# Depthwise convolution: eight half taps move from VectorE's running sum to products for TensorE, and one to ScalarE

## The chip, the cores and the metric

One Trainium2 chip, eight cores, one launch. Every core runs the same program on its own 64 of the 512 positions (and on up to 128 earlier ones that its mixers need); the cores exchange nothing, and each streams all the weights from HBM for itself. The time is that of one execution on the device, in microseconds, of the slowest core. All arithmetic is fp32.

## What is computed

Two decoder layers, each: half-step SwiGLU, a token mixer, half-step SwiGLU, with RMSNorm before and after each part. Layer 0 mixes with a spatial gating unit (SGU), layer 1 with a convolution module. Only the latter is touched:

```python
def conv_mixer(h, w_pw1, w_dw, b_dw, ln_g, ln_b, w_pw2):
    a, gate = jnp.split(h @ w_pw1, 2, axis=-1)
    y = a * jax.nn.sigmoid(gate)
    y = causal_depthwise_conv(y, w_dw, width=31) + b_dw      # per channel, 1024 channels
    y = jax.nn.silu(layer_norm(y, ln_g, ln_b))               # over the 1024 channels
    return y @ w_pw2
```

## The kernel before

The program is six sublayers in a row (`SUBS`): FFN, SGU, FFN, FFN, convolution, FFN. Weights arrive in pieces of 1 MB through a ring of 18 buffers (`w_raw`); SyncE loads a piece as soon as TensorE has used the one 18 places before it. All the waits are written by hand: each engine executes its own list in order, and `Signal` objects count events on semaphores.

The convolution sublayer (q = 4) on one core:

- TensorE multiplies by `w_pw1` in two halves (L1168): half 0 gives channels 0 to 511, half 1 channels 512 to 1023. ScalarE takes the sigmoid of the gate (L585), VectorE multiplies (`gate_product`, L736), for the three bands of 32 positions `M`; TensorE transposes (L1215) and ScalarE copies the result to `conv_in` (L605), channels on partitions. A *side* is 512 channels, that is four tiles of 128 channels; a *half tap* below is one of the 31 taps on one side.
- The 62 half taps are divided into three kinds. **Own taps** (`own_taps`, L976): VectorE itself adds weight times shifted input to `conv_y`, four instructions of 128x64, one for each tile. **VectorE products** (`tap_products`, L994): one instruction of 128x256 writes the product of all four tiles to a slot of `tap_dve`. **ScalarE products** (`scaled_taps`, L645): four instructions of 128x64 write to a slot of `tap_act`. TensorE adds both kinds of product, in the order `SUM_ORDER` (the two kinds interleaved evenly), by multiplying with the identity into a PSUM bank (`add_taps`, L1309, two matmul records for each half tap).
- There are 8 slots for each of the two engines. A product that reuses a slot waits until TensorE has added the one before it (`tap_added`).
- `summed(side)` (L964) is VectorE adding the PSUM bank to its own sum `conv_y`; below it is called "sum 0" and "sum 1". It waits for the side's last added tap.
- LayerNorm over channels: TensorE sums channels by a matmul with ones (`channel_sums`, L1323): "near mean" of side 0 after sum 0; VectorE subtracts it from `conv_y` (L929, L932); ScalarE squares (L667, L671); TensorE sums the squares. After sum 1 come the mean, the variance, the root (ScalarE L673), the reciprocal, the scaling, and Silu into `z_fm` (L677). Then TensorE multiplies by `w_pw2` (L1240), "the out product", and the last FFN follows (L1176).

TensorE's list from side 0's taps on, which sets the order around the change:

```python
add_taps(0, 0, 2)
turn(("turn", q, 1, M))
add_taps(0, 2, TAPS)
channel_sums("near mean")        # waits for sum 0
add_taps(1, 0, 12)
channel_sums("squares 0")
add_taps(1, 12, TAPS)
channel_sums("mean")             # waits for sum 1
channel_sums("squares 1")
out_chunks(q, nothing)
```

So all of side 1's products are added behind sum 0. `own_taps(side, first, last)` deals the side's VectorE products out evenly between its own taps: after the n-th of `count` own taps, products up to `(n + 1) * products // count` have been issued.

Of the kernel before, what the change touches and what calls it, by code (L numbers as in the profile page):

```python
# [23 lines left out]
TAPS = 31  # L24
# [16 lines left out]
M, L = (0, 1, 2), (1, 2)  # L41
# [48 lines left out]
def is_wide(phase):  # L90
    return phase[1] == 0 or (phase[0] == "in" and phase[1] == 1 and phase[2] < 2)
# [56 lines left out]

B_REACHES = 0

DVE_TAPS = (range(0, 5), range(0, 4))
ACT_TAPS = (range(5, 13), range(4, 16))
OWN_TAPS = (range(13, TAPS), range(16, TAPS))
DVE_DEALT, ACT_DEALT, OWN_DEALT = ([(side, j) for side in range(2) for j in taps[side]] for taps in (DVE_TAPS, ACT_TAPS, OWN_TAPS))
TAP_SLOTS = 8
SIDE = KT // 2
# [3 lines left out]
def sum_order(side):  # L160

    def share(taps):
        return [((n + 1) / len(taps), (side, j)) for n, j in enumerate(taps)]

    return [tap for _, tap in sorted(share(DVE_TAPS[side]) + share(ACT_TAPS[side]))]

# [31 lines left out]
def build_trunk(nc, x_in, params, spatial, causal, sgu_gain_shift, sgu_bias, weights, out):  # L198
    with ExitStack() as ctx:
# [92 lines left out]
        def col(c):  # L292
            return slice(c, c + 1)
# [15 lines left out]
        def sums(phase, unit):  # L309
            return bank[BANK_OF[phase, unit]]  # L310
# [21 lines left out]
        def pre_column(phase, unit):  # L332

            if is_wide(phase):
                return 1 if unit == "B" else 0
            pos = units_of(phase).index(unit)
            return 2 + pos if phase[1] == 1 else pos
# [212 lines left out]
        def _(act):  # L550
# [86 lines left out]
            def scaled_taps(first, last):  # L637

                for n in range(first, last):
                    side, j = ACT_DEALT[n]  # L640
                    if n >= TAP_SLOTS:
                        act.wait_ge(*tap_added.at(ACT_DEALT[n - TAP_SLOTS]))
                    for k in range(SIDE):
                        tile = SIDE * side + k
                        ins = act.activation(tap_act[:, n % TAP_SLOTS, k, :], conv_in[:, tile, CONV_AT + j:CONV_AT + j + OWN], ACT.Copy,  # L645
                                             scale=dw[:, tile, j:j + 1])
                    ins.then_inc(act_tap.now((side, j)), 1)

            def convolution():
# [12 lines left out]
                copy_turn(("turn", 4, 1, M))  # L662
                scaled_taps(done, len(ACT_TAPS[0]))
                act.wait_ge(*turn_copied.at(("turn", 4, 1, M)))
                scaled_taps(len(ACT_TAPS[0]), len(ACT_DEALT) - 3)
                act.wait_ge(*conv_dve.at(("near", 0)))
# [44 lines left out]
        def _(dve):  # L711
# [6 lines left out]
            def gate_product(phase, unit):  # L718

                _, q, n = phase  # L720
                i = gated_units.index((phase, unit))
                scalar_col = col(pre_column(phase, unit))
                if is_wide(phase):
                    rows = slice(0, P)
                    wide = HALF // 2 if (phase, unit) == (("in", 0, 5), "B") else HALF
                    to = h_b[:, n % 2, 0:wide] if unit == "B" else h_a[:, n % 2, int(unit[1])]
                    if n >= 2:
                        dve.wait_ge(*turn_done.at(("turn", 0, n - 2, unit[0])))
                else:
                    rows = slice(0, P if is_kind(q, "conv") else BAND * len(SUBS[q][SUPERS][n][0]))  # L730
                    wide = HALF // 2 if is_kind(q, "conv") else HALF
                    to = h[rows, banded.index((phase, unit)) % 6, 0:wide]
                    if h_turn_before(phase, unit) is not None:
                        dve.wait_ge(*turn_done.at(h_turn_before(phase, unit)))
                dve.wait_ge(*func_done.at((phase, unit)))
                dve.scalar_tensor_tensor(out=to, in0=sums(phase, unit)[rows, wide:2 * wide], scalar=pre_inv[rows, scalar_col],  # L736
                                         in1=gate[rows, i % 2, 0:wide], op0=ALU.mult, op1=ALU.mult).then_inc(made.now((phase, unit)), 1)
# [170 lines left out]
            def convolution():  # L908

                for band in M:  # L910
                    gate_product(("in", 4, 0), band)
                dve.wait_ge(par_loaded, 16)
                dve.wait_ge(*turn_copied.at(("turn", 4, 0, M)))
                own_taps(0, 0, 8)
                gate_product(("in", 4, 1), M[0])
                own_taps(0, 8, 10)
                gate_product(("in", 4, 1), M[1])
                own_taps(0, 10, 12)
                gate_product(("in", 4, 1), M[2])
                own_taps(0, 12, len(OWN_TAPS[0]))  # L920
                dve.wait_ge(*turn_copied.at(("turn", 4, 1, M)))
                own_taps(1, 0, 6)
                summed(0)
                own_taps(1, 6, 9)
                dve.wait_ge(*channels_summed.at("near mean"))
                dve.tensor_scalar(near_mean[:], channel_bank()[:, 0:OWN], 1.0 / (SIDE * P), None, ALU.mult).then_inc(conv_dve.now("near mean"), 1)
                own_taps(1, 9, 10)
                dve.wait_ge(*conv_dve.at("near mean"))
                dve.tensor_tensor(side_of(0), side_of(0), on_tiles(near_mean[:]), ALU.subtract).then_inc(conv_dve.now(("near", 0)), 1)  # L929
                own_taps(1, 10, len(OWN_TAPS[1]))  # L930
                dve.wait_ge(*own_tap.at((OWN_DEALT[-1], SIDE - 1)))
                dve.tensor_tensor(side_of(1), side_of(1), on_tiles(near_mean[:]), ALU.subtract).then_inc(conv_dve.now(("near", 1)), 1)  # L932
                summed(1)
                dve.wait_ge(*channels_summed.at("mean"))
                dve.tensor_scalar(ln_mean[:], channel_bank()[:, OWN:2 * OWN], 1.0 / D_MODEL, None, ALU.mult).then_inc(conv_dve.now("mean"), 1)
                dve.wait_ge(*conv_dve.at("mean"))
                dve.tensor_tensor(ln_inv[:], ln_mean[:], ln_mean[:], ALU.mult).then_inc(conv_dve.now("mean squared"), 1)
                dve.wait_ge(*conv_dve.at("mean squared"))
                dve.wait_ge(*channels_summed.at("squares 1"))
                dve.scalar_tensor_tensor(out=ln_root[:], in0=square_sums(), scalar=1.0 / D_MODEL, in1=ln_inv[:],  # L940
                                         op0=ALU.mult, op1=ALU.subtract).then_inc(conv_dve.now("variance"), 1)
                for side in range(2):
                    dve.tensor_tensor(side_of(side), side_of(side), on_tiles(ln_mean[:]), ALU.subtract).then_inc(conv_dve.now(("centred", side)), 1)
                dve.wait_ge(*rooted.at(("conv",)))
                dve.reciprocal(ln_inv[:], ln_root[:]).then_inc(conv_dve.now("inv"), 1)
                dve.wait_ge(*conv_dve.at("inv"))
                for side in range(2):
                    dve.tensor_tensor(side_of(side), side_of(side), on_tiles(ln_inv[:]), ALU.mult).then_inc(conv_dve.now(("scaled", side)), 1)
# [7 lines left out]
            def summed(side):  # L956

                dve.wait_ge(*tap_added.at(SUM_ORDER[side][-1]))
                if side == 0:
                    dve.wait_ge(*own_tap.at(((0, OWN_TAPS[0][-1]), SIDE - 1)))  # L960
                else:
# [4 lines left out]
            def own_taps(side, first, last):  # L966

                count, products = len(OWN_TAPS[side]), len(DVE_TAPS[side])
                for n in range(first, last):
                    j = OWN_TAPS[side][n]  # L970
                    for k in range(SIDE):
                        tile = SIDE * side + k
                        if n:
                            dve.wait_ge(*own_tap.at(((side, OWN_TAPS[side][n - 1]), k)))
                        before = conv_y[:, tile] if n else dw_b[:, tile].broadcast_to([P, OWN])
                        dve.scalar_tensor_tensor(out=conv_y[:, tile], in0=conv_in[:, tile, CONV_AT + j:CONV_AT + j + OWN],  # L976
                                                 scalar=dw[:, tile, j:j + 1], in1=before, op0=ALU.mult,
                                                 op1=ALU.add).then_inc(own_tap.now(((side, j), k)), 1)
                    tap_products(side, n * products // count, (n + 1) * products // count)
# [7 lines left out]
            def tap_products(side, first, last):  # L987

                for n in range(first, last):
                    j = DVE_TAPS[side][n]  # L990
                    i = DVE_DEALT.index((side, j))
# [581 lines left out]
```

## Time and profile before

| what | us |
|---|---|
| three runs | 623.5, 625.28, 649.83 (median 625.28) |
| profiled execution | 624.48 |
| its span on the slowest core (core 6), first to last instruction | 622.7 |
| spans of all eight cores | 618.1 to 622.7 |
| TensorE busy | 590.8 (95%) |
| VectorE, ScalarE busy | 109.8 (18%), 104.1 (17%) |

The page puts every instruction on one time axis that starts with the core's first instruction. A view by time lists instructions of one engine in order, merged when they are of the same form (`x12` is twelve of them); in square brackets stands how long the engine was idle before the row and who released it. The lines named L976 and so on are those of the kernel printed above. PEclk is the clock granted to TensorE as a share of full speed: 1.00 is 2.4 GHz and 0.50 is 1.2 GHz.

### The profile page before, as it was taken

How to read it: one execution, taken by the hardware profiler on the slowest of the kernel's cores; microseconds unless marked ns; L12 is line 12 of the kernel's file. 1: busy time of each engine (PE TensorE's matmuls, PEld its weight loads, DVE VectorE, ACT ScalarE, POOL GpSimd, SP SyncE). 2: the span in 40 equal slices, each digit the busy share in tenths (PEclk: the TensorE clock that was granted, in tenths of full speed). 3: DMA queues.
4: the chain of work that ended last, by engine and by line, in shares of the span. 5: the costliest groups of instructions: out<-in, count | busy, mean ns of one | idle time of the engine just before them, and what ended most of it. 6: DMA issues, size and time to landing. Idle time of an engine off the chain costs nothing.

```text
span 622.7 us, 11487 instructions; the slowest of 8 cores (618.1 to 622.7 us)
## 1 busy us (share of the span) xinstructions
PE 590.8 (95%) x5165; PEld 259.9 (42%) x5165; DVE 109.8 (18%) x353; ACT 104.1 (17%) x242; POOL 38.6 (6%) x72
## 2 busy tenths in 40 slices
PE   4999999999999999999999999999999987779995
PEld 1334343343344433354532355432355556423253
DVE  0000000000005203404100003100002398220002
ACT  1201011020001102111101111101110375311010
POOL 1300010000003100003000001100001200020000
PEclk9999999999999999999999999999999997789999
DMA  8999699999527195799999999999999999679992
GB/s 219 329 336 335 186 256 341 339 336 352 185 90 233 66 300 213 243 303 323 338 338 339 338 314 334 338 337 332 338 331 332 332 329 342 213 272 302 330 341 60
DMA packets 29457, 179.20 MB, mean 288 GB/s; under 512 B 6624, under 2 KB 7008, under 8 KB 8032
## 3 DMA queue, kind: packets, MB, share of 16 engines
q1 hardware_dynamic: 29264, 178.41, 86.2%
q8 instruction: 41, 0.67, 0.5%
q10 hardware_dynamic: 144, 0.05, 0.0%
q14 instruction: 8, 0.07, 0.0%
HBM read 178.19 MB, written 0.26 MB: 287 GB/s over the span
## 4 chain that ended last, share of the span: by engine, by line
PE 91%; DVE 5%; DMA 1%; ACT 1%; issue 1%; SPq 0%; DVEq 0%
PE bank L1176 30%; PE bank L1240 17%; PE bank L1069 17%; PE bank L1088 10%; PE bank L1054 9%; DVE conv_y L976 3%; PE bank L1168 2%; PE bank L1309 1%; DMA w_raw<-weights 1%; PE bank L1224 1%; PE bank L1323 1%; PE bank L1272 1%; PE bank L1291 0%; PE bank L1104 0%; ACT y L634 0%
## 5 line engine op out<-in xcount | busy, mean ns | idle before, releaser
L1176 PE MATMUL bank<-w_raw,xs 128*32 128x512 f32 x1600 | 192.3, 597 | 3.0 <-DVE xs L835 1.5
L1069 PE MATMUL bank<-w_raw,xs 128*128 128x512 f32 x240 | 111.6, 614 | 8.7 <-DMA w_raw<-weights 8.7
L1176 PEld LDWEIGHTS bank<-w_raw,xs 128*32 128x32 f32 x1600 | 61.8, 110 | 113.3 <-issue 113.1
L1240 PE MATMUL bank<-w_raw,h_fm 128*32 128x256 f32 x1408 | 81.1, 380 | 0.3 <-issue 0.3
L1069 PEld LDWEIGHTS bank<-w_raw,xs 128*128 128x128 f32 x240 | 45.0, 195 | 68.7 <-issue 63.9
L1088 PE MATMUL bank<-w_raw,h_fm 128*64 128x512 f32 (+1 forms) x176 | 59.8, 602 | 0.1
L1240 PEld LDWEIGHTS bank<-w_raw,h_fm 128*32 128x32 f32 x1408 | 46.4, 110 | 31.2 <-issue 3.3
L1054 PE MATMUL bank<-w_raw,xs 128*64 128x512 f32 (+1 forms) x256 | 54.8, 571 | 0.0
L585 ACT ACTIVATE gate<-bank,pre_inv 128x256 f32<-128x256 f32 (+2 forms) x47 | 21.5, 458 | 173.2 <-PE bank L1176 89.8
L527 POOL TENSOR_TENSOR sq<-x_fm 128x256 f32<-128x256 f32 (+2 forms) x13 | 12.5, 964 | 441.5 <-DVE x_fm L832 326.3
L736 DVE SCALAR_TENSOR_TENSOR h<-bank,pre_inv,gate 128x256 f32<-128x256 f32 (+2 forms) x30 | 13.6, 455 | 138.4 <-ACT gate L585 138.4
L1088 PEld LDWEIGHTS bank<-w_raw,h_fm 128*64 128x64 f32 (+1 forms) x176 | 21.6, 163 | 36.1 <-issue 36.1
L1054 PEld LDWEIGHTS bank<-w_raw,xs 128*64 128x64 f32 x256 | 17.0, 136 | 35.5 <-issue 34.6
L976 DVE SCALAR_TENSOR_TENSOR conv_y<-conv_in,par,conv_y 128x64 f32<-128x64 f32 x124 | 25.4, 272 | 0.0
L1168 PE MATMUL bank<-w_raw,xs 128*32 128x256 f32 x384 | 21.7, 380 | 0.4 <-DVE xs L835 0.4
L1240 PE MATMUL bank<-w_raw,g_fm 128*32 128x256 f32 x384 | 21.4, 380 | 0.3 <-ACT g_fm L600 0.3
L645 ACT ACTIVATE tap_act<-conv_in,par 128x64 f32<-128x64 f32 x80 | 19.9, 336 | 4.7 <-PE bank L1309 4.6
L756 DVE BATCH_NORM_STATS2 y_stats<-bank 128x6 f32<-128x256 f32 x13 | 5.5, 420 | 82.3 <-PE bank L1240 82.3
L512 POOL TENSOR_TENSOR sq<-sq 128x128 f32<-128x128 f32 (+7 forms) x42 | 19.1, 454 | 3.3
L736 DVE SCALAR_TENSOR_TENSOR h_a<-bank,pre_inv,gate 128x256 f32<-128x256 f32 x11 | 5.3, 484 | 76.1 <-ACT gate L585 76.1
L1168 PEld LDWEIGHTS bank<-w_raw,xs 128*32 128x32 f32 x384 | 12.4, 110 | 7.8 <-issue 0.8
L1240 PEld LDWEIGHTS bank<-w_raw,g_fm 128*32 128x32 f32 x384 | 12.1, 110 | 8.5 <-ACT g_fm L600 0.6
(136 smaller groups left out, 252.8 us busy)
## 6 DMA issues: line engine op xcount, KB each, us to landing
w_raw<-weights SPq DMA_DIRECT2D x167, 1024.0 KB, 22.4
w_raw<-weights SPq DMA_DIRECT2D x4, 256.0 KB, 8.6
x_fm<-x_in SPq DMA_DIRECT2D x2, 192.0 KB, 4.3
x_fm<-x_in SPq DMA_DIRECT2D x1, 384.0 KB, 12.0
mix_a<-spatial SPq DMA_DIRECT2D x1, 384.0 KB, 24.8
sgu_gain<-sgu_gain_shift SPq DMA_DIRECT2D x4, 64.0 KB, 3.3
sgu_shift<-sgu_gain_shift SPq DMA_DIRECT2D x4, 64.0 KB, 3.1
out<-x_fm SPq DMA_DIRECT2D x2, 128.0 KB, 2.6
```

What stands on the lines that cost most here:

```text
L512: pool.tensor_tensor(sq[:, 0:n, at], sq[:, 0:n, at], sq[:, n:2 * n, at], ALU.add).then_inc(squared.now(signal + (word,)), 1)
L527: pool.tensor_tensor(sq[:, :, at], x_fm[:, :, at], x_fm[:, :, at], ALU.mult).then_inc(squared.now((q, unit, "eight")), 1)
L585: act.activation(gate[rows, i % 2, 0:wide], src[rows, 0:wide], func, scale=scale).then_inc(func_done.now((phase, unit)), 1)
L645: ins = act.activation(tap_act[:, n % TAP_SLOTS, k, :], conv_in[:, tile, CONV_AT + j:CONV_AT + j + OWN], ACT.Copy, scale=dw[:, tile, j:j + 1])
L736: dve.scalar_tensor_tensor(out=to, in0=sums(phase, unit)[rows, wide:2 * wide], scalar=pre_inv[rows, scalar_col], in1=gate[rows, i % 2, 0:w ...
L976: dve.scalar_tensor_tensor(out=conv_y[:, tile], in0=conv_in[:, tile, CONV_AT + j:CONV_AT + j + OWN], scalar=dw[:, tile, j:j + 1], in1=befo ...
L1054: ins = pe.matmul(to, xs[:, k, B_TOKENS], rhs, start=(k == 0), stop=(k == KT - 1))
L1069: ins = pe.matmul(sums(phase, unit)[:], xs[:, k, A_TOKENS], raw(piece)[:, j * WIDE:(j + 1) * WIDE], start=(k == 0), stop=(k == KT - 1))
L1088: ins = pe.matmul(to, h_fm[:, kt, A_TOKENS if side == "A" else B_TOKENS], raw(piece)[:, at:at + WIDE], start=(kt == 0), stop=(kt == FT - 1))
L1168: ins = pe.matmul(to, xs[:, k, tokens(band)], rhs, start=(k == 0), stop=(k == KT - 1))
L1176: ins = pe.matmul(sums(phase, band)[strip(g), :], xs[:, k, tokens(band)], raw(piece)[:, j * WIDE:(j + 1) * WIDE], start=(k == 0), stop=(k ...
L1240: ins = pe.matmul(sums(phase, band)[strip(g), 0:Y_WIDE], out_operand(q, kt, band), raw(piece)[:, at:at + Y_WIDE], start=(kt == 0), stop=(k ...
```

## The change

The three kinds of half taps are dealt differently:

| | side 0 before | side 0 after | side 1 before | side 1 after | both before | both after |
|---|---|---|---|---|---|---|
| VectorE products | 5 | 8 | 4 | 9 | 9 | 17 |
| ScalarE products | 8 | 8 | 12 | 13 | 20 | 21 |
| own taps | 18 | 15 | 15 | 9 | 33 | 24 |
| added by TensorE | 13 | 16 | 16 | 22 | 29 | 38 |

Nine own taps go: eight become VectorE products, one a ScalarE product. The places in VectorE's list at which the gate products, sum 0 and the near mean stand among the own taps are moved to fit.

```diff
-DVE_TAPS = (range(0, 5), range(0, 4))
-ACT_TAPS = (range(5, 13), range(4, 16))
-OWN_TAPS = (range(13, TAPS), range(16, TAPS))
+DVE_TAPS = (range(0, 8), range(0, 9))
+ACT_TAPS = (range(8, 16), range(9, 22))
+OWN_TAPS = (range(16, TAPS), range(22, TAPS))
...
-                own_taps(0, 0, 8)
+                own_taps(0, 0, 6)
                 gate_product(("in", 4, 1), M[0])
+                own_taps(0, 6, 8)
+                gate_product(("in", 4, 1), M[1])
                 own_taps(0, 8, 10)
-                gate_product(("in", 4, 1), M[1])
-                own_taps(0, 10, 12)
                 gate_product(("in", 4, 1), M[2])
-                own_taps(0, 12, len(OWN_TAPS[0]))
+                own_taps(0, 10, len(OWN_TAPS[0]))
                 dve.wait_ge(*turn_copied.at(("turn", 4, 1, M)))
-                own_taps(1, 0, 6)
+                own_taps(1, 0, 2)
                 summed(0)
-                own_taps(1, 6, 9)
+                own_taps(1, 2, 4)
                 dve.wait_ge(*channels_summed.at("near mean"))
...
-                own_taps(1, 9, 10)
+                own_taps(1, 4, 5)
                 dve.wait_ge(*conv_dve.at("near mean"))
...
-                own_taps(1, 10, len(OWN_TAPS[1]))
+                own_taps(1, 5, len(OWN_TAPS[1]))
```

Nothing else is changed: the slots stay 8 for each engine, and TensorE's and ScalarE's lists are written in the same lines as before, with the new counts.

## Rows read from the trace of the kernel before

**Rows 1.** The page's first line.

```profile
span 622.7 us, 11487 instructions; the slowest of 8 cores (618.1 to 622.7 us)
```

**Rows 2.** Span and mean granted clock of one more core.

```profile
core 2: 618.1 us, clock 0.985
```

**Rows 3.** Chain that ended last, core 6: start us, us, what.

```profile
518.04 0.35 DVE conv_y L964
...
520.46 7.10 PE bank L1309 x24
```

**Rows 4.** VectorE by time, core 6: start us, us, instructions, idle before.

```profile
497.14 2.43 DVE L976 SCALAR_TENSOR_TENSOR conv_y<-conv_in,par,conv_y 128x64 f32<-128x64 f32 x12
499.49 0.42 DVE L994 TENSOR_TENSOR tap_dve<-conv_in,par 128x256 f32<-128x256 f32 x1
499.83 3.22 DVE L976 SCALAR_TENSOR_TENSOR conv_y<-conv_in,par,conv_y 128x64 f32<-128x64 f32 x16
...
517.97 0.41 DVE L964 TENSOR_TENSOR conv_y<-bank,conv_y 128x256 f32<-128x256 f32 x1
...
530.23 0.42 DVE L964 TENSOR_TENSOR conv_y<-bank,conv_y 128x256 f32<-128x256 f32 x1 [2.99 <-PE bank L1309]
```

**Rows 5.** ScalarE by time, core 6.

```profile
508.44 8.69 ACT L645 ACTIVATE tap_act<-conv_in,par 128x64 f32<-128x64 f32 x36
521.46 1.06 ACT L645 ACTIVATE tap_act<-conv_in,par 128x64 f32<-128x64 f32 x4 [4.33 <-PE bank L1309]
```

**Rows 6.** TensorE by time, core 6, convolution.

```profile
507.69 0.33 PE L1215 MATMUL bank<-ident,h 128*128 128x128 f32 x1 [1.83 <-DVE h L736]
507.85 1.03 PE L1309 MATMUL bank<-tap_act,ident 128*128 128x256 f32 x4
...
518.52 1.94 PE L1323 MATMUL bank<-conv_y,ones 128*128 128x64 f32 x8 [4.33 <-DVE conv_y L964]
...
522.07 1.06 PE L1309 MATMUL bank<-tap_dve,ident 128*128 128x256 f32 x2
522.92 2.06 PE L1309 MATMUL bank<-tap_act,ident 128*128 128x256 f32 x6
...
526.97 0.59 PE L1309 MATMUL bank<-tap_act,ident 128*128 128x256 f32 x2
527.40 1.00 PE L1323 MATMUL bank<-conv_sq,ones 128*128 128x64 f32 x8
```

**Rows 7.** Core 6: busy us by engine, granted clock, DMA share, GB/s.

```profile
518.50:524.10 5.60, 5.58 (x17) 4.88 (x18) 5.60 (x28) 2.40 (x10) 0.00 (x0) 0.50 0.99 325
524.20:530.20 6.00, 5.99 (x32) 5.04 (x30) 3.03 (x15) 3.12 (x9) 0.00 (x0) 1.00 0.99 352
534.40:541.10 6.70, 5.54 (x52) 2.56 (x56) 0.57 (x2) 4.37 (x10) 0.00 (x0) 0.50 0.65 248
548.10:551.40 3.30, 2.87 (x16) 0.91 (x20) 0.33 (x1) 0.00 (x0) 1.83 (x4) 0.50 0.88 293
```

**Rows 8.** TensorE by time, core 6, out product and first up-projection.

```profile
535.56 9.87 PE L1240 MATMUL bank<-w_raw,z_fm 128*32 128x256 f32 x128 [2.86 <-ACT z_fm L677]
...
548.53 3.33 PE L1176 MATMUL bank<-w_raw,xs 128*32 128x512 f32 x16 [1.48 <-issue]
```

**Rows 9.** The same two on core 2.

```profile
532.78 9.48 PE L1240 MATMUL bank<-w_raw,z_fm 128*32 128x256 f32 x128 [2.86 <-ACT z_fm L677]
...
545.37 1.92 PE L1176 MATMUL bank<-w_raw,xs 128*32 128x512 f32 x16 [1.48 <-issue]
```

**Rows 10.** Core 0: TensorE after a short pause, then the stretch's clock.

```profile
506.97 0.44 PE L1215 MATMUL bank<-ident,h 128*128 128x128 f32 x1 [1.84 <-DVE h L736]
```

**Rows 11.** Core 0, columns as in rows 7.

```profile
507.10:510.40 3.30, 3.30 (x9) 2.67 (x10) 3.30 (x18) 2.96 (x12) 0.00 (x0) 0.50 1.04 348
```

**Rows 12.** Core 6, weights after the convolution, columns as in rows 7.

```profile
536.00:545.00 9.00, 9.00 (x124) 4.56 (x120) 0.83 (x3) 2.78 (x6) 0.00 (x0) 0.71 0.31 127
558.00:561.00 3.00, 3.00 (x48) 1.23 (x44) 0.17 (x1) 1.52 (x2) 0.00 (x0) 1.00 0.27 33
```

## The prediction, made before the change was run

> **What bounds the kernel now.** I read the page's head first, for the span and the slowest core [rows 1], then the spans of the others (core 2 is through at 618.1 with the same work [rows 2]), then the chain of waits through the convolution, then each engine by time there. The reader is to see that the chain changes hands once. Up to sum 0 it lies on VectorE, which works without a pause from its first own tap to sum 0 at 517.97 [rows 3, 4]; TensorE stands idle for 4.33 us ahead of the near mean [rows 6], and ScalarE ends with a wait of 4.33 us for a free slot [rows 5]. From the near mean on the chain lies on TensorE: it adds sixteen half taps behind one another, and VectorE has been waiting 2.99 us when sum 1 can start at 530.23 [rows 3, 4]. So own taps are dear ahead of sum 0, and added taps are dear behind it. The change makes the first fewer (on both sides) and the second more (22 for 16). What follows sum 1 is fixed: 5.33 us to the out product [rows 8].
>
> A second thing to see is the clock. Behind its idle 4.33 us TensorE works at 0.50 (1.2 GHz) until 524.1 and at 1.00 afterwards [rows 7]; the out product begins at 0.50 again, and the next up-projection too [rows 7, 8].
>
> **VectorE up to sum 0.** Prices: twelve own instructions take from 497.14 to 499.49, so 0.196 each and 0.785 for a half tap of four; a product takes from 499.49 to 499.83, 0.34 [rows 4]. Ahead of sum 0 stood 18 own taps and 5 products of side 0, and 6 own taps and 1 product of side 1. After: 15 and 8, and 2 and 2. That is seven own taps less and four products more: 7 x 0.785 - 4 x 0.34 = 4.1 us. The three gate products are in both. Sum 0 comes at 517.97 - 4.1 = 513.8, if TensorE has added side 0 by then.
>
> **TensorE on side 0.** It has two half taps added before the transposes and 14 (formerly 11) behind them. At 0.43 us each (526.97 to 527.40 [rows 6]) that is 6.0 us. Before, they began at 507.85 [rows 6]; now the last gate product has 10 own taps and 5 products of side 0 ahead of it, not 12 and 3, so the transpose comes 2 x 0.785 - 2 x 0.34 = 0.9 earlier, and the last tap is added at about 513.0. This is hidden behind VectorE with 0.8 us to spare. On core 0 a stretch of 3.3 us here ran at 0.50 behind a pause of 1.84 us [rows 10, 11]; that would cost 1.65, and the cover of 0.8 would be gone: sum 0 0.8 later. The pause itself becomes 0.9 shorter, so I take nothing and keep 0.8 for the range.
>
> **TensorE behind sum 0.** The near mean follows sum 0 by 0.55 as before (517.97 to 518.52 [rows 4, 6]), so at 514.4. From there to sum 1 it took 530.23 - 518.52 = 11.7 us. Six more half taps add 6 x 0.43 = 2.6. Against that, 5.6 us of this stretch ran at half clock [rows 7] (a tap 0.85, 522.07 to 522.92, where 526.97 to 527.40 is 0.43 [rows 6]), which costs 2.8. TensorE's pause ahead of the near mean shrinks from 4.33 us to 514.4 - 513.0 = 1.4, which is under the 1.83 after which core 6 went on at full speed (the next four records took 1.03, as much as two take at 0.50, 1.06 [rows 6]); so I take full clock. Then 11.7 + 2.6 - 2.8 = 11.5, and sum 1 comes at 525.9, 4.3 us earlier. If the clock falls after all, the 2.8 come back: the gain is 1.5.
>
> **Who supplies those 22 taps.** VectorE, behind sum 0: 7 own taps (5.5), 7 products (2.4), sum, mean and two subtractions (at most 0.41 each, [rows 4]) end at 523.4, so 2.5 us ahead of sum 1. ScalarE pays one more half tap, 8.69 / 9 = 0.97 [rows 5]. It starts side 1 0.9 earlier, has made its first nine half taps of that stretch at 516.2, squares, and is through at about 521.5; TensorE wants the last of them at 525. New waits: VectorE's 17 products share 8 slots, so nine of them wait for TensorE (none did before). Eight reuse slots of side 0, added by 513.0 at the latest; VectorE reaches the first at 512, for a slot emptied ahead of the transposes (507.69 before the change [rows 6]), and the last at 521. The ninth wants side 1's first product to be added (about 516) and comes at 522. Behind these waits stand own taps and side 1's subtraction, and sum 1 behind that; the cover is over 5 us. ScalarE's wait for a slot of side 1 is tight (516.2 against 516.0) but has 3 us behind it. All of this is costed at nothing.
>
> **The out product.** It is 9.87 us on core 6, of which 5.6 at half clock (535.56 to 541.1 [rows 7, 8]). The pause ahead of it (2.86) stays, so the clock falls there as before; when it comes back may change. In the stretches at half clock it came back 5.6 us (near mean), 5.6 (out product) and 2.9 (up-projection) after the products had begun [rows 7, 8]. So the out product will see between 2.9 and 5.6, a saving of 1.35 to nothing; no row shows a longer one. I take the middle, 0.7. The first sixteen products of the up-projection took 3.33 on core 6 and 1.92 on core 2 [rows 8, 9], so there are 1.4 to be saved or nothing; as the slowest core sets the time, and a saving must reach every slow one, I take nothing and keep the 1.4 for the range.
>
> The Trainium skill (TensorE: Matmul & The Clock Gate, Part 1: The HAM clock gate) says that the gate's monitor runs freely and is not reset when a kernel starts, so that the place of the change varies from run to run. By it no saving could be counted on here, and the sum would be 620.2. The out product of core 2, 9.48 beside core 6's 9.87 [rows 8, 9], agrees that the place varies.
>
> **The sum.** The profiled execution took 624.5, 1.8 more than its span; the median of the runs is 0.8 above it, the lowest 1.0 below. 624.5 - 4.3 - 0.7 = 619.5.
>
> **Rivals.** (1) The out product saves nothing: 624.5 - 4.3 = 620.2. For it: its pause is the same 2.86, and two of the three stretches at half clock lasted the same 5.6 [rows 7]. Against it: on core 2 the product took 0.39 less, for the same work behind the same pause [rows 8, 9]. (2) The clock falls before the near mean all the same. For it: core 0 fell behind 1.84 us [rows 10, 11], and 1.4 is not far off; against it: core 6 did not behind 1.83. 624.5 - 1.5 = 623.0. (3) The gain is given back as a wait for weights, for the DMA engines are nearly full at 0.99 through the convolution [rows 7]. Against it: from 536 to 545 they are busy 0.31 and from 558 to 561 0.27 [rows 12], so 6.2 + 2.2 = 8.4 us stand idle because the ring is full; a last FFN that starts 5 us earlier uses that up first. If the weights decide anyway, 624.5. The same time holds if the nine half taps were hidden in some other way, that is, if the change doesn't shorten VectorE's path. (4) Slower: TensorE becomes the bound at half clock. All of the 11.5 us behind sum 0 at 1.2 GHz would take 23.0, sum 1 would come at 514.4 + 23.0 = 537.4, 7.2 late: 631.7. It decides from 2 x 4.3 = 8.6 us at half clock on; the longest such stretch with products was 5.6 [rows 7].
>
> **Chances.** Forecast (619.5, from 617.4 with the full 1.35 and 1.4) 0.46; (1) 0.25; (2) 0.18; (3) 0.07; (4) 0.04. The range goes from 617.4, less the 0.9 by which runs lie off the profiled one, 616.5, to case (2) with some of core 0's 0.8: 623.5. It leaves out (3) and (4). A change under 2% (12.5 us, about what a measurement of this kernel can tell from none) is all that the cases hold: none reaches 612.0 below or 637 above. Faster by more 0.01, within 0.97, slower 0.02.
>
> **What would show it.** Sum 0 near 513.8 and own taps 96 instructions, not 132; TensorE's pause ahead of the near mean under 2 us and PEclk 1.00 behind it; 22 taps at 0.43; VectorE still waiting 2 to 3 us for sum 1; sum 1 near 525.9; the out product 9.2 or less; no TensorE wait for weights behind 545. Wrong it would be if PEclk shows 0.50 behind 514, if VectorE or ScalarE stops for a slot ahead of sum 1, or if the up-projections wait for DMA.

## The result: the stage is 5 us shorter, the time on record is not

The changed kernel took 629.34 us (median of six runs, 628.58 to 631.52); the kernel before took 623.5 to 703.5 in the six runs on record beside it (median 630.17). The ratio on record to the kernel before is 1.0067, 95% interval 1.0042 to 1.0092. The forecast was 619.5, with a range up to 623.5. It was wrong: the time lies above the range, and it moved the other way.

The profiled execution took 629.3. The spans of its cores, with their mean granted clock, show where to look:

```profile
core 0: 614.1 us, clock 0.995
core 1: 615.5 us, clock 0.989
core 2: 627.3 us, clock 0.968
core 3: 627.5 us, clock 0.971
core 4: 626.9 us, clock 0.971
core 5: 626.4 us, clock 0.971
core 6: 613.9 us, clock 0.993
core 7: 615.8 us, clock 0.990
```

Four cores (613.9 to 615.8) are shorter than any core of the kernel before (618.1 to 622.7 [rows 1]), and four (626.4 to 627.5) longer than any, always two neighbours together: 2 and 3, 4 and 5. Such a couple of cores (0 and 1, 2 and 3, 4 and 5, 6 and 7) is called a pair below, and cores 0 to 3 and 4 to 7 are the two dies. The clock column separates the short from the long. I take the slowest core, 3, first through the convolution. VectorE by time:

```profile
495.28 0.87 DVE L976 SCALAR_TENSOR_TENSOR conv_y<-conv_in,par 128x64 f32<-128x64 f32 x4 [1.92 <-ACT conv_in L605]
...
512.73 0.44 DVE L964 TENSOR_TENSOR conv_y<-bank,conv_y 128x256 f32<-128x256 f32 x1
...
524.87 0.42 DVE L964 TENSOR_TENSOR conv_y<-bank,conv_y 128x256 f32<-128x256 f32 x1 [3.07 <-PE bank L1309]
```

From the first own tap to sum 0 are now 17.45 us, and to sum 1 29.59 us. Before, on core 6, the first own tap stood at 496.35:

```profile
496.35 0.87 DVE L976 SCALAR_TENSOR_TENSOR conv_y<-conv_in,par 128x64 f32<-128x64 f32 x4 [1.92 <-ACT conv_in L605]
```

so these were 21.62 and 33.88 us [rows 4]. The view of TensorE on core 3 answers to [rows 6, 8]:

```profile
511.51 0.59 PE L1309 MATMUL bank<-tap_act,ident 128*128 128x256 f32 x2
513.31 1.08 PE L1323 MATMUL bank<-conv_y,ones 128*128 128x64 f32 x8 [1.21 <-DVE conv_y L964]
...
530.21 8.80 PE L1240 MATMUL bank<-w_raw,z_fm 128*32 128x256 f32 x128 [2.86 <-ACT z_fm L677]
...
542.11 1.92 PE L1176 MATMUL bank<-w_raw,xs 128*32 128x512 f32 x16 [1.48 <-issue]
```

The pause ahead of the near mean is 1.21 us and no longer 4.33, the near mean takes 1.08 where it took 1.94, the out product 8.80 where it took 9.87, and the first up-projection 1.92 where it took 3.33. The last FFN thus starts 46.8 us after the first own tap (542.11 - 495.28), 5.3 earlier than the 52.2 of before (548.53 [rows 8] - 496.35). Now the stretches of core 3 with their granted clock, columns as in [rows 7]:

```profile
513.30:525.00 11.70, 11.52 (x60) 10.05 (x60) 8.63 (x39) 8.29 (x30) 0.00 (x0) 1.00 0.98 337
530.30:534.30 4.00, 4.00 (x48) 2.11 (x52) 0.00 (x0) 3.13 (x7) 0.00 (x0) 0.59 0.87 320
542.10:545.70 3.60, 3.59 (x40) 1.17 (x40) 0.16 (x1) 0.73 (x2) 1.40 (x4) 1.00 0.93 284
547.80:622.00 74.20, 72.78 (x718) 27.76 (x717) 5.23 (x16) 8.35 (x15) 1.25 (x4) 0.81 0.70 233
```

and the last of them on core 0:

```profile
547.80:609.00 61.20, 59.40 (x717) 24.82 (x706) 5.45 (x16) 8.34 (x15) 0.83 (x3) 1.00 0.82 279
```

The same 717 or 718 matmul records take 72.8 us of TensorE on core 3 and 59.4 on core 0. On core 3 a third clock level, 0.81, lies on the last FFN from 546.4 us to its end; 59.4 / 0.81 is 73. That costs some 13 us, more than the stage gained, and the slowest core sets the time. All six runs of the changed kernel had one or two such pairs of cores, 11 pairs of 24. The ratio on record sets three of these runs, in which a pair at 0.81 did not count as a disturbance, against runs of before whose times (623.5 to 625.75) are those of runs without one; so it doesn't tell what the change does.

### The profile page after: what moved, and what is told of

The parts are those of the page before. It is cut to its first block, busy times and chain, and to the rows that moved or that the text cites. A ratio compares the mean times of both kernels' runs of the same rounds, so it can differ in the third digit from the quotient of the medians.

```text
span 627.5 us, 11499 instructions; the slowest of 8 cores (613.9 to 627.5 us)
## 1 busy us (share of the span) xinstructions
PE 600.8 (96%) x5183; PEld 262.5 (42%) x5183; DVE 105.4 (17%) x325; ACT 104.9 (17%) x246; POOL 38.5 (6%) x72
## 4 chain that ended last, share of the span: by engine, by line
PE 92%; DVE 4%; DMA 1%; ACT 1%; issue 1%; SPq 0%; DVEq 0%
PE bank L1176 31%; PE bank L1240 18%; PE bank L1069 17%; PE bank L1088 10%; PE bank L1054 9%; DVE conv_y L976 2%; PE bank L1168 2%; PE bank L1309 2%; DMA w_raw<-weights 1%; PE bank L1224 1%; PE bank L1272 1%; PE bank L1323 1%; DVE tap_dve L994 0%; PE bank L1291 0%; PE bank L1104 0%
## 5 line engine op out<-in xcount | busy, mean ns | idle before, releaser
L1176 PE MATMUL bank<-w_raw,xs 128*32 128x512 f32 x1600 | 199.1, 614 | 3.0 <-DVE xs L835 1.5
L1240 PE MATMUL bank<-w_raw,h_fm 128*32 128x256 f32 x1408 | 84.2, 394 | 0.0
L1240 PEld LDWEIGHTS bank<-w_raw,h_fm 128*32 128x32 f32 x1408 | 46.8, 113 | 33.4 <-issue 2.2
L976 DVE SCALAR_TENSOR_TENSOR conv_y<-conv_in,par,conv_y 128x64 f32<-128x64 f32 x88 | 18.9, 297 | 0.0
L610 ACT ACTIVATE h_fm<-bank 128x512 f32<-128x512 f32 (+3 forms) x15 | 7.3, 484 | 50.3 <-PE bank L1224 50.3
```

Of the source, the lines that this page charges most:

```text
L1176: ins = pe.matmul(sums(phase, band)[strip(g), :], xs[:, k, tokens(band)], raw(piece)[:, j * WIDE:(j + 1) * WIDE], start=(k == 0), stop=(k ...
L1240: ins = pe.matmul(sums(phase, band)[strip(g), 0:Y_WIDE], out_operand(q, kt, band), raw(piece)[:, at:at + Y_WIDE], start=(kt == 0), stop=(k ...
```

## Experiments

The question was whether the change brings the level 0.81 on. Three theories stood when the first runs were made. A: it comes when both cores of a pair start the last FFN at full clock (before, most started it at 0.50 [rows 7, 8]). B: it comes from the denser taps, some time later. C: it comes from any rise out of a pause into dense work. Later two more: D, it falls on a pair by chance, whatever the version; E, the change makes it more frequent.

The measure is taken from the cores: in each run, a pair whose two mean clocks are 0.978 or less is counted as a pair at 0.81, and the spans of all other cores are pooled ("free cores"); within each version the two kinds of cores lie 0.013 or more apart in mean clock.

The first four versions:

```diff
# a_pause: after, VectorE's output(q), ahead of new_x(q, bands[0])
+                        if q == 4:
+                            for i in range(8):
+                                dve.tensor_tensor(tap_dve[:, i], conv_in[:, 0:SIDE, 0:OWN], conv_in[:, SIDE:KT, 0:OWN], ALU.mult)
# the other three: TensorE
+            def keep_warm(n):
+                for _ in range(n):
+                    pe.matmul(turn_bank(("taps", 1))[:, SIDE * OWN:2 * SIDE * OWN], ident[:], tap_act[:, 0].rearrange("p k n -> p (k n)"),
+                              start=True, stop=True)
# a_warm: after, with keep_warm(6) behind channel_sums("squares 1"), keep_warm(2) and keep_warm(3) around turn_back(4, bands[0])
# b_warm: before, with the last two;  a_tail: after, with the first alone
```

They were run first on a chip on which the kernel before itself took 653.67 us and all its pairs were below 0.978. There none of the theories could be told apart. What was expected:

> The changed kernel with eight idle VectorE instructions (8 x 0.34 = 2.7 us) put ahead of the last new x of the convolution, so that TensorE's pause before the last FFN grows and the FFN should start at 0.50, as it did on seven of eight cores before the change. Theory A (the level 0.81 comes when both cores of a pair start the last FFN at full clock): no core shows 0.81, spans of about 614.5 + 2.7 + 1.5 = 619, time near 620. Theory B (it comes from the denser taps of the convolution, some us later): pairs still fall to 0.81, slowest span about 627 + 4 = 631. Theory C (any rise out of a pause into dense work): still 0.81, as B.

> The changed kernel with idle TensorE products (identity times a tap, result not used): 6 in the pause behind sum 1, 2 and 3 in the pauses between the out product and the last FFN; each 0.43 us, so that the clock should stay at 1.00 from the taps on. Theory A: 0.81 in as many pairs as in the changed kernel or in more, slowest span 625 to 627. Theory B: the same. Theory C: no 0.81, every core near 614 - 1.7 = 612, time near 614.

> The kernel before, taps untouched, with 2 and 3 idle TensorE products in the pauses between the out product and the last FFN, so that the FFN starts at 1.00 and not at 0.50. Theory A: pairs fall to 0.81 here too, slowest span about 622.7 - 1.4 + 13 = 634. Theory B: no 0.81, about 621 (time 623). Theory C: as A, or nothing, since the pause is only half filled.

> The changed kernel with the 6 idle products behind sum 1 alone: the out product runs at 1.00 all through (7.05 us instead of 8.8), the pause before the last FFN stays. Theory A: 0.81 where the FFN starts at full clock on both cores of a pair; if the pause now lets the clock fall, no 0.81 and spans of 614 to 616. Theory B: 0.81 in about half of the pairs, slowest 625 to 627. Theory C: 0.81 as in the changed kernel, since the last pause is the same.

Measured beside before's 653.67: a_pause 654.32, a_warm 648.07, b_warm 654.83, a_tail 648.65, no interval for any; so no difference between them is shown. What the runs did show is the level itself, long before the convolution, in the last input products of the SGU and behind them. Core 4 of a_tail, a busy stretch and those behind it:

```profile
243.00:257.00 14.00, 14.00 (x166) 5.30 (x162) 5.89 (x14) 2.19 (x3) 0.00 (x0) 1.00 0.62 207
257.30:272.40 15.10, 14.94 (x156) 6.35 (x152) 2.49 (x6) 3.81 (x6) 0.00 (x0) 0.81 0.88 276
272.60:277.90 5.30, 5.30 (x108) 3.06 (x100) 0.00 (x0) 0.25 (x1) 0.00 (x0) 1.00 1.03 303
278.10:293.10 15.00, 15.00 (x230) 7.50 (x222) 3.90 (x14) 1.47 (x4) 1.88 (x4) 0.81 1.00 342
```

So on this chip 0.81 needs no tap of the convolution and no pause before it (14.00 of 14.00 us busy at 1.00 in front of the first). That speaks against B and C as the only causes.

Three of them (not a_tail), with the changed kernel unaltered, then ran on another chip, together with 27 runs of before, whose median was 633.39.

> The changed kernel as it is, beside the three others of this group. On a chip on which the kernel before shows the level 0.81 nowhere: 0.81 in the last FFN on one to three pairs of cores, spans near 627 there and near 614 elsewhere, slower than before by 0.5 to 1%. On a chip on which the kernel before shows 0.81 as well: no second fall to explain, so faster than before by the 4 to 8 us that the stage itself gained.

> The changed kernel with 2.7 us of idle VectorE work ahead of the last new x, on a chip on which the kernel before shows no 0.81. Theory A (full-clock start of the last FFN on both cores of a pair): no 0.81, spans near 619, time near 620. Theory B (denser taps): 0.81 stays, slowest span near 631. Theory C (rise out of a pause): as B.

> The kernel before with 2 and 3 idle TensorE products between the out product and the last FFN, on a chip on which the kernel before shows no 0.81. Theory A: 0.81 appears in the last FFN, slowest span near 634. Theory B: none, 621. Theory C: 0.81 or nothing.

> The changed kernel with idle TensorE products in all pauses from sum 1 to the last FFN, on a chip on which the kernel before shows no 0.81. Theory A and B: 0.81 in pairs, slowest span 625 to 627. Theory C: none, every core near 612, time near 614. On a chip that shows 0.81 in all versions: faster than the changed kernel by 1.7 (the out product's stretch at 0.50).

Then a third group, with 17 runs of before (median 634.4), on the chance of 0.81, on two terms of the forecast's sum, and on a better version:

```diff
# b_fill: before, TensorE
                 add_taps(0, 2, TAPS)
+                wait_turn_bank(("taps", 1))
+                for _ in range(9):
+                    pe.matmul(turn_bank(("taps", 1))[:, SIDE * OWN:2 * SIDE * OWN].rearrange("p (k n) -> p k n", n=OWN), ident[:],
+                              conv_in[:, 0:SIDE, BEFORE:MID], start=True, stop=True)
                 channel_sums("near mean")
# side0: after, with side 1's taps and its list on VectorE as before
+DVE_TAPS = (range(0, 8), range(0, 4))
+ACT_TAPS = (range(8, 16), range(4, 16))
+OWN_TAPS = (range(16, TAPS), range(16, TAPS))
# best: a_warm with
+DVE_TAPS = (range(0, 8), range(0, 7))
+ACT_TAPS = (range(8, 16), range(7, 20))
+OWN_TAPS = (range(16, TAPS), range(20, TAPS))
+                own_taps(1, 2, 5)
...
+                own_taps(1, 5, 6)
...
+                own_taps(1, 6, len(OWN_TAPS[1]))
```

after_d is the changed kernel once more.

> The changed kernel once more, for the share of pairs at 0.81. Theory D (0.81 falls on a pair of cores by chance, whatever the version): a share of pairs like that of the kernel before in the same group, 10 to 30%, and cores outside such pairs 5 to 6 us shorter than before (615 beside 620.5). Theory E (the change brings 0.81 on): at least twice the share of before.

> The kernel before, no tap moved, with 9 idle TensorE products (3.9 us) in its pause ahead of the near mean. It tests the clock's term alone: if the 0.50 behind that pause costs 2.8 us, cores outside 0.81 pairs come at 620.6 - 2.8 = 617.8, and the near mean and the taps behind it run at 1.00. If the gain of the change comes from VectorE's shorter list alone, they stay at 620.6.

> One part alone: side 0 as in the change (8 VectorE products, 15 own taps), side 1 as before. Sum 0 comes 3 x 0.785 - 3 x 0.34 = 1.3 earlier, TensorE's pause ahead of the near mean stays near 4 us and the clock falls as before: 619.3 outside 0.81 pairs. If each side carries its part of the 5.5 us by its number of own taps, 3 of 9: 618.8; if side 0 carries it all, 615.

> The change with two of side 1's VectorE products given back to own taps (TensorE 2 x 0.43 less, VectorE 2 x 0.445 more, of its 3 us of waiting) and with the idle products of the version that fills the pauses from sum 1 to the last FFN. Theory D: outside 0.81 pairs about 1 us under that version's 613.2, so 612; pairs at 0.81 near 623.5; ahead of the kernel before in like runs by 1.3%.

What these two groups gave (spans in us; "runs without" are the times of runs in which no pair was at 0.81):

| group, version | pairs at 0.81 | free cores, median | cores in such pairs, median | runs without | ratio to before |
|---|---|---|---|---|---|
| 2 before | 21 of 108 | 620.65 | 631.85 | 12: 623.12 to 626.34 | |
| 2 after_c | 3 of 28 | 615.15 | 626.30 | 4: 618.3 to 620.76 | 0.9919 (0.9878 to 0.9961) |
| 2 a_pause_c | 7 of 44 | 618.60 | 630.00 | 5: 621.42 to 624.38 | 0.9974 (0.9945 to 1.0003) |
| 2 b_warm_c | 9 of 40 | 619.40 | 630.85 | 3: 622.36 to 623.96 | 0.9974 (0.9942 to 1.0005) |
| 2 a_warm_c | 11 of 40 | 613.15 | 624.40 | 1: 615.73 | none given |
| 3 before | 23 of 68 | 619.95 | 632.55 | 2: 623.54, 623.63 | |
| 3 after_d | 8 of 24 | 614.95 | 626.55 | 1: 620.63 | none given |
| 3 b_fill | 6 of 24 | 617.00 | 630.10 | 1: 621.18 | none given |
| 3 side0 | 11 of 28 | 618.60 | 658.05 | 1: 622.24 | none given |
| 3 best | 12 of 48 | 611.30 | 623.00 | 2: 613.86, 614.73 | 0.9851 (0.9809 to 0.9893) |

**The level 0.81.** The kernel before has it too: 44 of 176 pairs, 25%; the changed kernel 11 of 52, 21%, in the same two groups. Theory E asked for twice the share of before and fell short in both (11% beside 19%, 33% beside 34%). With its first six runs the changed kernel comes to 22 of 76, 29%; the clocks of the runs of before beside those six are not on record. So D fits and E has no support, but counts of this size don't exclude a smaller effect of the version. B falls because before, with the old taps, has as many. A falls with b_warm_c and a_pause_c. In the first the last FFN starts at full clock on all eight cores of the profiled run, here on core 6:

```profile
547.83 1.92 PE L1176 MATMUL bank<-w_raw,xs 128*32 128x512 f32 x16 [0.18 <-issue]
```

and the share is 9 of 40, beside 21 of 108 for the kernel before, which started it so on one core of its first profile and on five in that of before_p. In the second it starts behind a pause of 3.84 us and at 0.50, again on all eight, here on core 7:

```profile
545.49 3.54 PE L1179 MATMUL bank<-w_raw,xs 128*32 128x512 f32 x16 [3.84 <-issue]
```

and the share is still 7 of 44.

C is not settled by these groups. In a_warm_c and best the pauses from the near mean to the last FFN's start are filled to 1.2 us or less, and they still have 11 of 40 and 12 of 48 pairs at 0.81. But a pause of 1.53 us ahead of that FFN's second band was left in them, and in the profile of best the level began 4.3 us behind that band's start (548.7 on core 4):

```profile
544.40 3.64 PE L1176 MATMUL bank<-w_raw,xs 128*32 128x512 f32 x32 [1.53 <-DVE xs L835]
```

Four profiles caught the level on a chip on which only some pairs have it: those of the changed kernel, after_d, a_warm_c and best. On each of their twelve cores at the level it began 4.1 to 4.9 us behind the first product that follows a pause of about 1.5 us: with the changed kernel the pause ahead of the first band (1.48), with the idle products, which fill that one, the pause ahead of the second (1.53). The other twenty cores had the same pauses and no such level, so the pause alone doesn't set it off.

By medians the price of the level is 11 to 13 us between the free cores and the others in every version of these groups but side0. It is not the whole price: 24 of the 111 pairs in the two groups lost 27 us or more against the free cores' median (12 of 44 in the kernel before, 1 of 11 in the changed one), up to 119 us at a mean clock of 0.81 over the whole run. No profile caught such a run; a mean of 0.81 means that the level lay on nearly all of it and not on the last FFN alone.

**The last pause.** best_full fills that pause too, and before_p is the kernel before once more, for a profile that has caught the level:

```diff
# best_full: best, TensorE, the part of the last FFN ahead of its second band
+                        if q == LAST:
+                            keep_warm(3)
```

> The version with filled pauses and two products given back, with 3 idle TensorE products more in the last pause that is left, 1.53 us ahead of the last FFN's second band. Theory C (0.81 comes out of a pause into dense work): no pair at 0.81 in the last FFN, all cores near 611. Theory D (chance, whatever the version): a share of pairs like that of before in the same group, free cores within 0.5 us of 611.3.

> The kernel before, unaltered, for a profile of an execution in which a pair is at 0.81. Theory D: the stretch lies in the last FFN, as in the changed kernel, and lasts to its end. Theory B or E: it lies elsewhere, or nothing is caught.

They met a chip on which the level hardly occurs. The nine runs of before beside them had it on 2 of 36 pairs, both in one run, of 739.63 us; the other eight took 623.17 to 624.81, free cores at 619.60. before_p took 622.48 and caught no such pair. best_full had none of 20, took 613.47 to 615.24 (median 614.56), free cores at 610.75, ratio 0.9845 (0.983 to 0.986). 0 of 20 beside 2 of 36 doesn't tell C from D. So best and best_full ran side by side once more, as best_e and best_full_e:

> The better version once more, as the measure of this chip: it has a pause of TensorE of some 1.5 us ahead of the last FFN's second band, the only one over 1.3 us from the near mean to the last FFN's end. Theory C (0.81 follows a rise out of a pause into dense work) and theory D (by chance on a pair, whatever the version) both expect pairs at 0.81 here in about the share of the kernel before on the same chip, 19 to 34% on two chips and 6% on a third, and free cores at 610 to 612 us, ratio 0.985. If before has fewer than one pair in ten here, the two can't be told apart.

> The same with the pause ahead of the second band filled, so no pause of TensorE over 1.3 us is left ahead of the place where the level began in the profiles. Theory C: no pair at 0.81 (0 or 1 of some 40), whatever the version beside it has. Theory D: the share of the version beside it, so 8 to 14 of 40 on a chip on which that has 20 to 35%. Both: free cores at 610.5 to 611.5 us, ratio 0.984 to 0.985 from runs without the level.

This chip was like the first: before took 658.61 us (eleven runs) with no pair above 0.978, best_e 650.01 with a ratio of 0.9854 (0.9807 to 0.99), best_full_e 655.53 with 0.9881 (0.9821 to 0.994; of four of its six runs, the other two took 688.53 and 692.83). The share can't be compared where every pair has the level, but the profiles answer the question for this chip. TensorE of core 0 of best_full_e, with the longest pause from the near mean on (0.61), and the filled one (a wait of 0.23 left):

```profile
534.65 1.08 PE L1323 MATMUL bank<-conv_y,ones 128*128 128x64 f32 x8 [0.61 <-DVE conv_y L964]
...
561.01 1.92 PE L1176 MATMUL bank<-w_raw,xs 128*32 128x512 f32 x16 [0.18 <-issue]
...
564.92 1.46 PE L1329 MATMUL bank<-tap_act,ident 128*128 128x256 f32 x6
566.62 3.64 PE L1176 MATMUL bank<-w_raw,xs 128*32 128x512 f32 x32 [0.23 <-DVE xs L835]
```

and its stretches with their clock:

```profile
528.60:561.00 32.40, 30.81 (x258) 23.89 (x257) 21.72 (x90) 21.60 (x72) 0.47 (x1) 1.00 0.46 151
561.00:575.00 14.00, 13.75 (x144) 5.65 (x148) 2.09 (x6) 2.76 (x5) 3.30 (x8) 1.00 0.87 283
575.30:590.10 14.80, 14.80 (x116) 4.65 (x112) 0.48 (x1) 1.07 (x2) 0.00 (x0) 0.81 1.00 308
590.30:594.20 3.90, 3.90 (x40) 1.12 (x35) 0.48 (x1) 0.47 (x1) 0.00 (x0) 1.00 1.00 323
```

The convolution and 14 us of the last FFN run at 1.00, from the near mean on without a pause over 0.61 us; then the level comes for 15 us. On core 0 of best_e, where that pause is not filled, it comes at nearly the same place:

```profile
566.25 3.64 PE L1176 MATMUL bank<-w_raw,xs 128*32 128x512 f32 x32 [1.53 <-DVE xs L835]
```

```profile
570.00:575.00 5.00, 5.00 (x51) 1.78 (x47) 0.65 (x2) 2.02 (x3) 0.00 (x0) 1.00 0.84 300
575.30:590.10 14.80, 14.80 (x116) 4.59 (x112) 0.48 (x1) 1.07 (x2) 0.00 (x0) 0.82 1.01 319
```

C falls as the cause on this chip: no rise out of a pause stands ahead of the level, and the pause doesn't move it. On a chip on which a quarter of the pairs have it, the version without the last pause never ran.

**The terms of the sum.** b_fill moves no tap and only keeps TensorE at work ahead of the near mean. Its idle products, the near mean, and then VectorE's two sums, on core 0:

```profile
513.18 4.05 PE L1477 MATMUL bank<-conv_in,ident 128*128 128x256 f32 x18
517.41 1.08 PE L1323 MATMUL bank<-conv_y,ones 128*128 128x64 f32 x8 [0.18 <-DVE conv_y L964]
...
523.16 0.70 PE L1309 MATMUL bank<-tap_dve,ident 128*128 128x256 f32 x2 [0.30 <-DVE tap_dve L994]
```

```profile
516.86 0.40 DVE L964 TENSOR_TENSOR conv_y<-bank,conv_y 128x256 f32<-128x256 f32 x1
...
527.02 0.42 DVE L964 TENSOR_TENSOR conv_y<-bank,conv_y 128x256 f32<-128x256 f32 x1 [0.89 <-PE bank L1309]
```

From the near mean to sum 1 are 9.6 us on every core (here 527.02 - 517.41) instead of core 6's 11.7, so here full clock alone brought 2.1. It could not bring the 2.8 of the sum: with before's list on VectorE, TensorE has caught up with it and waits for a product (0.30 at 523.16), and VectorE's own wait has shrunk from 2.99 to 0.89. Free cores are 2.95 faster (619.95 to 617.00); that is more than 2.1, as five cores of this profile also ran the last FFN's first products at full clock (core 0 did not: 3.29). side0 moves three own taps of side 0 and leaves the pause, on core 4:

```profile
516.80 1.94 PE L1323 MATMUL bank<-conv_y,ones 128*128 128x64 f32 x8 [4.02 <-DVE conv_y L964]
```

The clock falls as before (1.94 here; on four of the eight cores it fell only behind the near mean, which took 1.08 there), and the free cores gain 1.35 (619.95 to 618.60) where 1.3 was expected. So side 0's taps bring 1.3, and the larger part hangs on side 1, whose fewer own taps ahead of sum 0 shorten the pause until the clock holds.

**A better version.** best takes two VectorE products of side 1 back and fills the pauses. On core 4 VectorE sums at

```profile
511.86 0.43 DVE L964 TENSOR_TENSOR conv_y<-bank,conv_y 128x256 f32<-128x256 f32 x1
523.25 0.42 DVE L964 TENSOR_TENSOR conv_y<-bank,conv_y 128x256 f32<-128x256 f32 x1 [1.09 <-PE bank L1309]
```

with 1.09 us of waiting left of 3.07, and the out product takes

```profile
528.59 7.11 PE L1240 MATMUL bank<-w_raw,z_fm 128*32 128x256 f32 x128 [0.21 <-ACT z_fm L677]
```

instead of 8.80. Free cores come at 611.30, 8.65 faster than before and 3.65 faster than the change; the ratio is 0.9851, its interval clear of 1, though it rests on two runs of each version without the level. best_full's 0.9845, on another chip and from five runs beside eight, is as good; the last pause is worth no more than the intervals' width, so best is the version to keep. The change itself has 5.0 to 5.5 of this; the idle products add 2.0 in their group (615.15 to 613.15), and the two products given back about 1, by a comparison across two chips. On the chip with the level everywhere it keeps its lead (0.9854).

## Why the prediction was wrong

**VectorE up to sum 0: right.** 4.1 us less was forecast. From the first own tap to sum 0 were 21.62 us before (496.35 to 517.97) and are 17.45 now: 4.17.

**TensorE on side 0: right.** Its last tap starts at 511.51 and VectorE's sum 0 at 512.73; hidden, as said. The early fall of core 0 [rows 11] is gone.

**TensorE behind sum 0: right.** Pause 1.21 (forecast 1.4), full clock (1.00 from 513.3 to 525.0), near mean to sum 1 11.56 us on each of the eight cores (11.5), sum 1 4.29 earlier relative to the first own tap (33.88 to 29.59; 4.3). The 2.1 of b_fill doesn't speak against the 2.8: it holds for a list in which TensorE waits for VectorE, and in the change it doesn't wait between the near mean and its last tap.

**Suppliers: right.** VectorE waits 3.07 us for sum 1 (2.5 was forecast); neither VectorE nor ScalarE stops for a slot ahead of it.

**The out product and the up-projection: too low.** The out product gained 1.07 on core 3 (0.7 forecast, 1.35 the bound). The 1.4 of the up-projection, which I set to nothing, came in full there: 1.92, not 3.33. Core 1 got neither (9.91 and 3.35). Free cores are 5.0 to 5.5 us faster in the two groups, beside a forecast of 5.0; runs without 0.81 took 618.3 to 620.76, median 620.4 of five, beside the forecast 619.5. That these come so close is in part luck: on core 3 the terms add up to 6.8 (4.29, 1.07 and 1.41), and cores like core 1 pull the median back.

**The step that failed is that of the rivals and the range.** The sum carried everything behind sum 1 over at its old length but for the two clock terms, and the range's upper end, 623.5, was rival (2), a stretch at 0.50 in the convolution. No case let the last FFN run at another clock than 1.00 or 0.50, since no row of the profiled execution of before shows one. The runs showed a third level, 0.81, that fell on 11 of the 24 pairs of the first six runs and, in the two later groups, on about a quarter of the pairs in either version, mostly at 11 to 13 us for the run. So runs of one kernel lie in clusters: before 623 to 626 and 632 to 636 and more, the change 618 to 621 and 628 to 632 and more. Three runs of before, one of them at 649.83, were no ground for a range of 7 us. Rivals (2), (3) and (4) didn't come: full clock behind the near mean, no TensorE wait for weights from the convolution on, no long stretch at 0.50; (1), an out product that gains nothing, came on core 1 alone.

The Trainium skill (TensorE: Matmul & The Clock Gate, Part 1: The HAM clock gate) names a peak-current limiter that brings a die to 13/16 of full clock when three of its cores run dense matmuls, and holds it while the load lasts. The level (0.81 on core 3) and its lasting to the end of the FFN there agree with the trace. Its reach doesn't: pairs of cores fell, while the other pair of the same die stayed at 1.00, and all eight cores had run dense products at 1.00 for most of 500 us before. Nor does its lasting on the chip of a_tail, where it ended while TensorE was busy (5.30 of 5.30 us at 1.00 from 272.6 on).

## What stays open

What sets the level off on one pair and not on another, in the same program and the same run, and on every pair of two of the five chips of the experiments, isn't settled. The experiments show that it needs neither the new taps nor a full clock at the last FFN's start, and, on the two chips on which every pair has it, no pause. On the others it kept to the products behind a pause of about 1.5 us (546.4 with a start at 542.11 on core 3 of the changed kernel), and whether filling the last such pause prevents it there is open. For the kernel before only mean clocks of runs with the level exist, so the place of its stretches isn't shown. Whether a thinner last FFN escapes it wasn't tried.

## What to carry to other kernels

Read the granted clock of every core before believing that a time has moved: an edit of 5 us was hidden by a clock level that mostly costs 11 to 13 us and falls on either version, and comparing cores with cores at the same level showed the gain that the ratio of runs turned round. When work goes from the engine that is late to one that waits, count the pause that it removes as well as the work that it adds: here the added taps (2.6 us) were paid for by the half-clock stretch that the shorter pause avoided. A pause of TensorE that can't be removed can be filled with products whose result isn't used: nine of them in the old kernel gave free cores 3 us without moving a tap.

## What the hardware showed unexpectedly

The granted clock has a third level, 0.81, which two neighbouring cores take together and their die's other pair need not. In the four profiles that caught it on chips where only some pairs have it, it began between 545 and 551 us and lasted to the end of the last FFN. On two others, where before took 653.67 and 658.61 us, it came and went on every core: in stretches of 15 us on one die and of 3 to 32 us on the other, on some cores from about 260 us on, on others from 20 to 30 us on. The kernel before thus had it on 19%, 34% and 6% of its pairs on three chips and on all of them on two.
